# The last experts' weight loads in halves, and the first expert's biases in four row groups

### Which function is being tuned?

```python
def moe_ffn(a, w_router, b_router, w_gate_up, b_gate_up, w_down, b_down):
    ...
    for e in range(N_EXPERTS):
        gu = t @ w_gate_up[e] + b_gate_up[e]
        gate = jnp.minimum(gu[:, :D_EXPERT], SWIGLU_LIMIT)
        up = jnp.clip(gu[:, D_EXPERT:], -SWIGLU_LIMIT, SWIGLU_LIMIT)
        act = gate * jax.nn.sigmoid(SWIGLU_ALPHA * gate) * (up + 1.0)
        y = y + gates[:, e:e + 1] * (act @ w_down[e] + b_down[e])
    return y.reshape(b, s_len, d)
```

### Which lines change?

- Expert 0: its gate and up biases, before two separate pairs of matmuls, become four matmuls in a row, each on its own 32 rows of the array, behind the gate's matmuls. The refill of the gate's second half waits on a signal of the gate's last weight matmul, and no longer on the bias.
- Expert 30 (last but one): its down is loaded as two halves of 2 MB with a semaphore each, the first issued when the first half of the buffer is used up. TensorE waits for each half by itself.
- Expert 31 (last): the same for its gate.

```diff
@@ block.sync
-            refill(gate_full, 1, load_gate, 1, 0, 2)
+            refill(first_used, 2, load_gate, 1, 0, 2)
...
-            next_down(2 * more_pairs, E - 2)
-            next_gate(2 * one_less + 1, 1, E - 1)
+            for k, used, arrived in ((0, down_used, late_down), (1, down_full, down_loaded[1])):
+                refill(used, 2 * more_pairs, load_part, w_down[k], w_dn[E - 2, :, 4 * k * D:4 * (k + 1) * D], arrived)
+            for k, used, arrived in ((0, gate_used, late_gate), (1, gate_full, gate_loaded[1][1])):
+                refill(used, 2 * one_less + 2, load_part, w_gate[1][k], w_gu[E - 1, 0, :, 4 * k * D:4 * (k + 1) * D], arrived)
@@ first_gate
+                mm.then_inc(first_used, 1)
                 pe.wait_ge(loaded["b_gu"], 16)
                 pe.wait_ge(first_chosen, 1)
-                bias(0, 0, bank_a, start=False).then_inc(gate_full, 1)
+                for n in range(2):
+                    for u, b in enumerate((bank_a, bank_b)):
+                        r = slice(32 * (2 * u + n), 32 * (2 * u + n) + 32)
+                        mm = nc.tensor.matmul(b[64 * n:64 * n + 64, :], chosen[r, 0, :], bgu[r, :],
+                                              start=(u == 1), stop=False, skip_group_check=True)
+                        if n == 1 and u == 0:
+                            mm.then_inc(gate_full, 1)
@@ expert
+                if late:
+                    loaded_by[2] = [late_down, down_loaded[1]]
+                if last:
+                    loaded_by[0] = [late_gate, gate_loaded[1][1]]
...
-                    projection(p, bank_a, w_gate[p], loaded_by[0], (by_pair, by_pair), gate_used, gate_full)
+                    projection(p, bank_a, w_gate[p], loaded_by[0], (16 if last else by_pair, by_pair), gate_used, gate_full)
...
-                if first:
-                    bias(1, p, bank_b)
```

More of the change, by code:

```diff
@@ L332, in layer_kernel @@
         first_used, first_back = sem("first_used"), sem("first_back")
-        turn_down, late_up = sem("turn_down"), sem("late_up")
+        turn_down, late_up, late_down, late_gate = [sem(n) for n in ("turn_down", "late_up", "late_down", "late_gate")]
         seats_ready = sem("seats_ready")
@@ L937, in gather @@
                 mm.then_inc(gathered, 1)
[L939 to L945, removed]
             def both_biases(p):
@@ L1079, in expert @@
                 pe.wait_ge(back_ready, g + 1)
-                arrived, counts = (last_down[0] + last_down[1], (16,) * 4) if last else ((turn_down, down_loaded[1]) if turn else loaded_by[2], (16 * (2 - p) if turn else by_expert, by_expert))
+                arrived, counts = (last_down[0] + last_down[1], (16,) * 4) if last else ((turn_down, down_loaded[1]) if turn else loaded_by[2], (16 * (2 - p) if turn else 16 if late else by_expert, by_expert))
                 step = DC // len(arrived)
```

### What does the profiler show before the change?

One profiled execution on the slowest core, in us unless ns is written; L12 is line 12 of the kernel. 1 busy time (PEld: TensorE's weight loads), 2 busy tenths in 40 slices (PEclk: granted clock), 3 DMA queues, 4 the chain that ended last, 5 costly groups with the idle time before them and its releaser, 6 DMA issues.

```text
span 1132.4 us, 13295 instructions
## 1 busy us (share of the span) xinstructions
PE 1088.3 (96%) x5272; PEld 473.5 (42%) x5272; DVE 248.5 (22%) x710; ACT 170.9 (15%) x381; POOL 4.1 (0%) x11
## 2 busy tenths in 40 slices
PE   9999999999999999999999999999999999999987
PEld 5878747524343434343324243434343333333322
DVE  1336623411212112121212121211121211111112
ACT  1315514211111101010101010101010101010002
POOL 0000100000000000000000000000000000000000
PEclk9999999999999999999999999999999999999999
DMA  9456148599999999999999999999999999999994
GB/s 368 180 227 255 55 179 361 210 397 428 427 428 430 427 429 429 431 435 431 428 435 433 428 431 433 427 427 432 432 429 432 435 429 429 436 429 428 434 421 203
DMA packets 24495, 434.31 MB, mean 384 GB/s; under 512 B 2960, under 2 KB 3344, under 8 KB 6032
## 3 DMA queue, kind: packets, MB, share of 16 engines
q1 hardware_dynamic: 23888, 431.77, 89.7%
q10 hardware_dynamic: 576, 2.10, 0.5%
HBM read 432.81 MB, written 1.05 MB: 383 GB/s over the span
## 4 chain that ended last, share of the span: by engine, by line
PE 67%; DMA 29%; DVE 1%; issue 1%; SPq 1%; ACT 1%; DVEq 0%
PE bank L962 22%; PE bank L1091 17%; DMA gains_late<-in_w_gate_up 13%; DMA slots<-in_w_down 13%; PE bank L588 7%; PE bank L934 5%; DMA mid<-in_w_gate_up 3%; PE bank L735 2%; PE bank L975 2%; PE bank L622 2%; PE bank L577 1%; PE bank L952 1%; PE bank L833 1%; PE bank L811 1%; PE bank L611 1%
## 5 line engine op out<-in xcount | busy, mean ns | idle before, releaser
L1091 PE MATMUL bank<-slots,work 128*64 128x512 f32 x1024 | 233.6, 604 | 16.0 <-DMA slots<-in_w_down 11.1
L962 PE MATMUL bank<-slots,work 128*64 128x512 f32 x992 | 217.3, 594 | 6.0 <-DMA slots<-in_w_gate_up 6.0
L1091 PEld LDWEIGHTS bank<-slots,work 128*64 128x64 f32 x1024 | 71.6, 138 | 154.6 <-issue 135.1
L962 PEld LDWEIGHTS bank<-slots,work 128*64 128x64 f32 x992 | 71.2, 137 | 150.9 <-issue 150.9
L1520 DVE TENSOR_SCALAR work<-bank 128x512 f32<-128x512 f32 x32 | 22.1, 692 | 453.9 <-PE bank L962 450.2
L962 PE MATMUL bank<-mid,work 128*64 128x512 f32 x512 | 113.4, 595 | 5.0 <-DMA mid<-in_w_gate_up 5.0
L962 PE MATMUL bank<-gains_late,work 128*64 128x512 f32 x512 | 113.3, 595 | 2.8 <-DMA gains_late<-in_w_gate_up 2.8
L962 PEld LDWEIGHTS bank<-mid,work 128*64 128x64 f32 x512 | 35.3, 137 | 82.3 <-issue 72.9
L975 PE MATMUL bank<-work 64*128 64x512 f32 x256 | 67.9, 628 | 0.7 <-ACT work L1778 0.7
L962 PEld LDWEIGHTS bank<-gains_late,work 128*64 128x64 f32 x512 | 35.4, 137 | 79.0 <-issue 72.9
L1533 DVE TENSOR_SCALAR work<-bank 128x256 f32<-128x256 f32 x64 | 27.0, 421 | 180.4 <-PE bank L962 180.4
(11 more groups left out here) (215 smaller groups left out, 698.9 us busy)
## 6 DMA issues: line engine op xcount, KB each, us to landing
slots<-in_w_gate_up SPq DMA_DIRECT2D x21, 4096.0 KB, 30.0
slots<-in_w_down SPq DMA_DIRECT2D x19, 4096.0 KB, 19.6
slots<-in_w_down SPq DMA_DIRECT2D x24, 2048.0 KB, 14.5
mid<-in_w_gate_up SPq DMA_DIRECT2D x11, 4096.0 KB, 28.3
slots<-in_w_gate_up SPq DMA_DIRECT2D x21, 2048.0 KB, 14.7
gains_late<-in_w_gate_up SPq DMA_DIRECT2D x10, 4096.0 KB, 31.5
gains_late<-in_w_gate_up SPq DMA_DIRECT2D x11, 2048.0 KB, 17.5
mid<-in_w_gate_up SPq DMA_DIRECT2D x10, 2048.0 KB, 15.4
```

The lines of the kernel that those rows point to most:

```text
L962: mm = nc.tensor.matmul(b[64 * n:64 * n + 64, :], lhsT(c), w[c // 4][:, c % 4, n * 512:(n + 1) * 512], start=(first and c == 0), stop=(c = ...
L1091: mm = nc.tensor.matmul(bank_d[64 * n:64 * n + 64, :], actT[:, j, h, :], w_down[k][:, i % 4, n * 512:(n + 1) * 512], start=(i == 0), stop= ...
```

### How long did it take before?

| | before |
|---|---|
| time, median of 3 runs | 1131.26 us (1129.92 to 1131.43) |
| the profiled execution | 1134.27 us, its span 1132.4 us |
| TensorE (PE) busy | 1088.3 us, 96% |
| VectorE (DVE) busy | 248.5 us, 22% |
| ScalarE (ACT) busy | 170.9 us, 15% |
| DMA | 434.31 MB, mean 384 GB/s |
| granted TensorE clock | 0.994 |

### Did it help?

The edit hardly moved the run time (-0.23%).

| | before | with the change |
|---|---|---|
| time, median of 20 runs each | 1131.51 us | 1128.82 us |
| span of the profiled execution | 1132.4 us | 1128.3 us |
| TensorE busy | 1088.3 us | 1085.1 us |

The ratio is 0.9977 (95% interval 0.9971 to 0.9983): 2.7 us faster.

What follows compares the result with a forecast made beforehand. The prediction took the weight stream as the bound, with TensorE waiting at the end for a 4 MB transfer. It summed 1131.26 - 1.0 (start) - 2.05 (end) = 1128.2 us, range 1126.4 to 1130.6 us.

Steps and rivals of the forecast that it cites:

- the first two of the stated outcomes: Whole kernel's time: faster by over 0.2%, given 0.62, and within 0.2%, given 0.34.
- The start: Expert 0's first gate refill: released about 1.0 us sooner, with 1.0 us carried through the saturated weight stream.
- the 1.26: First slice of the weight stream: 1.26 us of idle queue in 22.6 us, 1.0 us of it taken as closed.
- The end: Last-but-one down and last gate: waits of 1.32 and 1.63 us go, 2.95 us, net 2.05 us.
- The given-back term: Before the last up: its first half lands about 1103.0, wanted at 1102.3; 0.7 us of wait, perhaps 0.9, comes back.
- The way to the other side: End of the stream: smaller transfers cause queue gaps, the start gives nothing, kernel takes 1132.3 us; slower given 0.04.

### Why was the prediction right, and where a step of it failed?

The main cause of the 2.7 us is two things that add: the last expert's gate in halves, which brings the end 1.7 us sooner, and expert 0's biases in row groups, which save TensorE about 1.1 us and put the weight stream 1.0 to 1.4 us ahead. With only these two edits the kernel took 1128.63 us against 1131.77 for the kernel before beside it (ratio 0.9970), with all four 1128.82 against 1131.51 (0.9977).

- The time. 1128.2 us was forecast, with 1126.4 to 1130.6 as the range; 1128.82 was measured. The gain was put at 3.05 us and came out at 2.7, or 0.23%, with an interval (0.17 to 0.29%) that straddles the 0.2% between the first two of the stated outcomes.
- The start, right in size by luck, wrong in cause. The prediction said that releasing the first refill a second earlier closes an idle second of the queue, worth 1.0 us, and that the 1.07 us which TensorE saves on the second bias group "overlaps with the same second and is not added". This step failed: the release was worth nothing that shows, and TensorE's own time was worth the microsecond. The size came out because both candidates were about a microsecond. Nor was the idle time closed that the prediction read from the first slice from 230 us on: that slice rose only from 406 to 413 GB/s, which by its own sum leaves 0.9 us of the 1.26, and the slice also holds the gaps before later refills. With the early release alone the kernel took 1131.77 us against 1131.97, and the queue moved 14.48 MB from 1.5 to 40 us after expert 0's gate began, as without it (14.43 to 14.65). With the biases in row groups alone and the refill released as before it took 1130.41, and the queue moved 14.93 MB in that stretch; the mean of the three kernels with row groups less that of the four without, 14.94 - 14.52 MB at 430 GB/s, is 1.0 us. Far down the stream the lead is still there: from the start of expert 0's gate to the start of expert 29's up, 828.74 us passed with the early release alone and 828.45 to 829.47 in the other three without row groups, but 827.06 to 827.83 with them. Each of the next refills (up, then down) is released by TensorE as it uses up a buffer. With only the first one early, the queue ran low before the next ones instead, at 204 GB/s near 234 us and 238 GB/s near 247 us. Only TensorE's saved microsecond moves them all: with the row groups alone the down refill was issued 21.68 us after expert 0's gate began, with the early release alone 22.81.
- The end, right in mechanism, 0.3 us too large. The prediction took away the waits of 1.32 us before the last-but-one down and 1.63 us before the last gate, 2.95 us in all, and let the next transfer in the queue, the first half of the last up, give back a wait of 0.7, "perhaps 0.9" us; its net of 2.05 takes the 0.9. Both waits went, and the gate began 3.09 us sooner. The given-back term was mis-sized: the up now waited 1.14 us for its half and began 8.23 us behind the gate, where 6.92 is the distance with no wait. That is 1.31 us, so 1.78 us were left before the up and 1.74 before the last down, and not 2.05.
- What the prediction did not say: the landing of that first half of the last up caps the gain, and makes the halved down worthless here. With the last gate alone in halves, the last down came 1.69 us sooner of the 1.74, and the up did not wait. With each trace shifted so that the up of expert 29 falls on its start in the trace before, this up began at 1103.41 us, and in the whole change, where it waited for its half, at 1103.33: TensorE reaches the last up just as its half has landed. What the earlier down adds is waited away there.
- The way to the other side. The prediction feared that smaller transfers would leave gaps in the queue; none showed: from 230 us on, in slices of 22 us, it moved 413 GB/s in the first and 422 to 438 in all others before the last. The real danger of halving lay elsewhere: with the down alone in halves the kernel took 1134.11 us against 1131.97. The time won before the last gate, which still came whole, gathered into one wait of 3.09 us, and after it TensorE ran for most of 4 us at the lower clock (0.57 granted on average), so that the gate took 8.78 us instead of 7.09 in the execution that was traced. In the whole change the gate's halves break that wait up, and 1.14 us before the up is the longest that is left at the end.

What stays open: how much the start is worth beyond the microsecond. With the row groups alone the kernel took 0.7 to 2.6 us less than before by the ratio, TensorE saved 1.13 us ahead of the down refill, the bytes give 1.0 us, and the time to expert 29's up gives 1.4, with a scatter of up to 1 us among kernels that do not differ in this. All agree within that scatter, and one trace of each kernel does not tell more.

### What carries over to other kernels?

When a compute engine releases a stream buffer by buffer, as TensorE does here, ask of an earlier release of one buffer whether it only moves the idle time to the next: here it did (1131.77 us against 1131.97), and what counted was the engine's own time while the queue still ran low between refills. At the end of such a stream, split first the transfer whose whole landing the engine waits for last, then look at where the next one lands: here that capped the gain at 1.7 of the 2.95 us that had been waited. And be wary of gathering short waits into a long one just before the end: here a wait of 3.09 us was followed by the lower clock, and nothing behind it hid the 1.7 us that this cost.

### What did the runs show of the hardware?

The clock fell after waits of very different length, 1.65 us and 3.09 us among them, and not each time. The two rows below are the same down of 32 matmuls in the middle of the stream, after the same wait of 1.65 us, in the timelines of the run with the early refill alone and of the one with the gate halves alone:

```profile
628.92 8.78 PE L1092 MATMUL bank<-slots,work 128*64 128x512 f32 x32 [1.65 <-DMA slots<-in_w_down]
```

```profile
627.25 7.09 PE L1094 MATMUL bank<-slots,work 128*64 128x512 f32 x32 [1.65 <-DMA slots<-in_w_down]
```

One took 1.7 us longer: its granted clock was 0.63 from 628 to 632 us, against 1.00 from 626 to 630 us in the other. It cost nothing there: the next down that waits for its transfer starts 658.06 - 628.92 = 29.14 us later in the one and 656.38 - 627.25 = 29.13 us later in the other, having waited 0.80 us in the first and 2.49 us in the second. In the middle the transfer sets the pace and swallows the loss; before the last gate, where TensorE's work sets the end, the same loss came through whole (with the down of expert 30 alone in halves the kernel took 1134.11 us against 1131.97).
